# Weight loads of two GEMM stages asked for one strip earlier in GpSimd's program

## The diff under test

Inside the two loops the limit handed to `loads` moves. In the z stage it goes up by two blocks (capped at the stage's end), so that before the add of strip i GpSimd issues what the end of z strip i+1 frees, where it used to issue what the end of strip i-1 frees. In the output projection it goes up by two blocks, one strip, so that before the add of strip o it issues both blocks of strip o+2, once strip o's are used up. The number, order and size of the loads, the four slots and all arithmetic stay as they are.

```diff
         for i in range(NK):
-            loads(NPS + 56 + i + NSLOT)
+            loads(NPS + 56 + min(i + 2, NK) + NSLOT)
             E.wait_ge(act_wrote, ("sqz", i))
...
         first = UNIT[("out", 0, 16, 16)]
         for o in range(NK - 1):
-            loads(first + 2 * o + NSLOT)
+            loads(first + 2 * o + 2 + NSLOT)
             E.wait_ge(act_wrote, ("sq2", o))
```

## The computation

```python
y = y + d_skip[:, None] * xh
y = rmsnorm(y.reshape(b, l, SSD_WIDTH) * jax.nn.silu(z), ssd_norm_w)   # z: 2048 columns of h @ w_in
...
u = jax.nn.silu(layernorm(u, cf_ln_w, cf_ln_b))
out = jnp.concatenate([y.astype(h.dtype), u], axis=-1) @ w_out          # 4096 x 2048
...
xp = xp + m
f, p_ffc = conv_ffn(rmsnorm(xp, norm_ffn_w[i]), p_ffc0, *ffn_w)          # w_up comes next
```

## Baseline

| | |
|---|---|
| time, median of 3 runs | 2534.93 us (2533.44 to 2535.9) |
| the profiled execution's own time | 2539.47 us |
| span of its slowest core (core 4); all cores | 2538.3 us; 2520.8 to 2538.3 us |
| TensorE busy | 2392.3 us, 94% |
| VectorE, ScalarE, GpSimd busy | 49%, 33%, 25% |
| z stage, core 4, 1120 to 1260 us | TensorE busy 128.76 of 140 us, granted clock 0.98 |
| its end and the first output strip, 1260 to 1310 us | TensorE busy 33.03 of 50 us, granted clock 0.86 |
| output projection, 1310 to 1470 us | TensorE busy 159.87 of 160 us, granted clock 1.00 |
| loads `wsl<-w_in`, `wsl<-w_out` | 512 KB each, median 6.2 and 6.3 us from issue to landing |

### Its profile

The page is one execution under the profiler, slowest core; times in us unless marked ns, Lnnn a source line. Parts: engine busy times, 40 slices in busy tenths (PEclk is TensorE's granted clock), DMA queues, the critical chain, the costliest instruction groups (busy, mean ns, idle before and its releaser), DMA issues.

```text
span 2538.3 us, 41748 instructions; the slowest of 8 cores (2520.8 to 2538.3 us)
## 1 busy us (share of the span) xinstructions
PE 2392.3 (94%) x15900; PEld 1495.4 (59%) x15900; DVE 1238.7 (49%) x1693; ACT 845.3 (33%) x1606; POOL 623.6 (25%) x798
## 2 busy tenths in 40 slices
PE   4899999899999999999779998999999999999995
PEld 2576555456555655556446665666666666666663
DVE  3687545554545555537833335644431134432456
ACT  3665545222222222226520002544420034420443
POOL 0000000554554545512221121110101011011223
PEclk9999999999999999999989999999999999999998
DMA  9553365342333332412245444444444544445913
GB/s 215 112 121 60 58 108 82 86 96 67 93 88 70 90 85 71 101 31 51 50 90 115 102 102 79 78 74 73 77 63 70 79 77 73 75 56 80 139 23 141
DMA packets 114085, 215.88 MB, mean 85 GB/s; under 512 B 26400, under 2 KB 63392, under 8 KB 113824
## 3 DMA queue, kind: packets, MB, share of 16 engines
q0 software_dynamic: 44496, 136.02, 32.5%
q1 hardware_dynamic: 69392, 77.18, 10.8%
HBM read 319.53 MB, written 33.04 MB: 139 GB/s over the span
## 4 chain that ended last, share of the span: by engine, by line
PE 85%; DVE 6%; DMA 3%; issue 3%; ACT 2%; POOL 1%; SPq 0%; DVEq 0%; ACTq 0%; POOLq 0%
PE pb L463 56%; PE pb L790 10%; PE pb L683 10%; DMA arena<-xT 1%; PE pb L810 1%; DVE work L1430 1%; DMA o_x<-work 1%; PE pb L623 1%; PE pb L620 1%; POOL work L1685 1%; PE pb L656 1%; DVE arena L1516 1%; PE pb L660 1%; DVE work L1266 1%; PE pb L610 1%
## 5 line engine op out<-in xcount | busy, mean ns | idle before, releaser
L463 PE MATMUL pb<-arena,wsl 128*128 128x363 bf16 (+5 forms) x10080 | 1609.2, 322 | 63.3 <-DMA wsl<-w_in 13.9
L463 PEld LDWEIGHTS pb<-arena,wsl 128*128 128x128 bf16 x10080 | 987.4, 99 | 661.7 <-issue 103.8
L1266 DVE SCALAR_TENSOR_TENSOR work<-work,prm_s 128x1120 f32<-128x1120 bf16 (+2 forms) x304 | 415.8, 1370 | 465.1 <-ACT work L1157 327.2
L790 PE MATMUL pb<-arena,wsl 128*128 128x363 bf16 (+1 forms) x1728 | 266.9, 318 | 0.5 <-DVE arena L1506 0.5
L683 PE MATMUL pb<-arena,work 128*128 128x342 bf16 (+1 forms) x1984 | 249.3, 284 | 5.5 <-DVE work L1378 5.5
L790 PEld LDWEIGHTS pb<-arena,wsl 128*128 128x128 bf16 x1728 | 168.9, 98 | 98.1 <-issue 0.8
L1141 ACT CAST work<-pb 128x364 bf16<-128x364 f32 (+1 forms) x172 | 79.0, 463 | 420.3 <-PE pb L463 404.9
L683 PEld LDWEIGHTS pb<-arena,work 128*128 128x128 bf16 x1984 | 163.1, 98 | 85.8 <-issue 11.9
L1491 DVE TENSOR_TENSOR arena<-arena,pb 128x362 f32<-128x362 f32 (+2 forms) x144 | 75.1, 531 | 228.1 <-PE pb L790 203.6
L1547 POOL DMA_DIRECT2D wsl<-w_up x86 | 45.5, 529 | 490.2 <-PE pb L463 455.2
L1600 POOL TENSOR_TENSOR work<-work,arena 128x512 f32<-128x512 f32 x64 | 76.2, 1190 | 219.9 <-ACT work L1027 197.9
(11 more groups left out here) (212 smaller groups left out, 2151.6 us busy)
## 6 DMA issues: line engine op xcount, KB each, us to landing
wsl<-w_in POOLq DMA_DIRECT2D x92, 512.0 KB, 6.2
wsl<-w_up POOLq DMA_DIRECT2D x86, 512.0 KB, 5.3
work<-st_ssm SPq DMA_DIRECT2D x64, 256.0 KB, 3.3
o_sssm<-work SPq DMA_DIRECT2D x64, 256.0 KB, 2.2
wsl<-w_out POOLq DMA_DIRECT2D x32, 512.0 KB, 6.3
wsl<-w_down POOLq DMA_DIRECT2D x32, 352.0 KB, 4.4
arena<-xT SPq DMA_DIRECT2D x20, 448.0 KB, 8.1
arena<-xT SPq DMA_DIRECT2D x16, 545.0 KB, 3.6
```

The lines of the kernel that those rows point to most:

```text
L463: x = pe.matmul(pb[bank][:, 0:n], lhsT=w[:, k, :], rhs=rhs(k), start=(first and k == 0), stop=(last and k == nk - 1))
L790: x = pe.matmul(pb[b][:, 0:n], lhsT=w[:, k, :], rhs=gv[:, half * nb + k, a:a + n], start=(half == 0 and k == 0), stop=(half == 1 and k == ...
L1266: x = dve.scalar_tensor_tensor(out=dst[:, 0:n], in0=src[:, i:i + n], scalar=w[:, i:i + 1], in1=dst[:, 0:n], op0=ALU.mult, op1=ALU.add)
```

## Forecast, written ahead of the run

TensorE was taken to bound the kernel (94% busy), so the change pays only where it waits for a late-asked block: 2534.9 - 9.9 = 2525.0 us, range 2520.5 to 2530.5.

## Timing with the edit

The edit hardly moved the run time (-0.4%).

The kernel with the change took 2525.74 us (median of 6 runs, 2524.99 to 2526.93). Against runs of the kernel before on the same chips the ratio is 0.996, 95% interval 0.9949 to 0.9971: about 10 us of 2535. All ratios here compare fast runs alone: in some executions the cores of a die ran at a lower clock for longer, and these are left out.

The account below looks back on a forecast made before the run.

Parts of the forecast that it names:

- The place: Step from z stage to output projection: TensorE idles 10.25 us for output strip 0's second block, which GpSimd asked for late.
- What stays of the gap: Ahead of the first oy tile: about 2 us of idleness stay, waiting for ScalarE's last gated strip.
- The slower pace after the gap: First output tiles: matmuls took 191 ns apiece against 161 before the gap; this slower pace was expected to go with it.
- The size per core: Seam into the output projection: core 4 gains about 10.6 us, a core that waited 9.2 us some 8.
- The sum: Whole kernel: 9.9 us taken off 2534.9, giving 2525.0 us.
- The gain reaches the end: After the seam: what follows is bound by TensorE, so the gain should reach the kernel's end.
- 0.4 to 2 us of further waits within the output projection: Output projection itself: only 0.4 to 2 us of waiting remain to be removed.
- The way to no gain: Z stage: issue ahead of the add delays the chain 0.57 us on 16 strips, losing 9.1 us; 0.10 within 0.2%.
- A mis-sized step without effect: Output strip 0's second block: issued once z strip 13 is used, some 25 us sooner, landed by the z stage's end.

## Review

### Why the prediction was right

2525.0 us were forecast and 2525.74 measured, and the mechanism was the one forecast; that the two numbers agree to 0.7 us is in part luck. The main cause: before the change TensorE waited 9.2 to 10.4 us on every core, between the z stage and the output projection, for one 512 KB weight block that GpSimd had asked for only behind an add of squares. With the z loop's change alone the kernel gains as much (0.9966 of the time before); with the output loop's change alone, nothing that can be measured (1.0008); with that block as late as before but waited for only where it is used, as much again, within the interval (0.9965, 0.9939 to 0.9991). Below, a strip is a block of 128 output columns; each output strip has oc tiles, which use the convolution's half, and oy tiles, which use the gated scan's half.

- **The place: right.** Core 4 idled from 1277.98 to 1288.23 us ahead of the first output tile; after the change the last z tile and the first output tile run in one group without idleness.
- **What stays of the gap: right.** The forecast left about 2 us ahead of the first oy tile, for ScalarE's last gated strip. It is 2.03 to 2.05 us on the eight cores, and 0.2 us more stand ahead of the second oc tile.
- **The slower pace after the gap: right, and a quarter of core 4's gain.** The forecast had the first 80 matmuls behind the gap return from 191 ns apiece to 161. The windows of TensorE on core 4 show it: start:end, us, busy us of TensorE, its weight loads, VectorE, ScalarE and GpSimd, granted clock, DMA share, GB/s; first the kernel before, then after.

```profile
1278.00:1288.00 10.00, 0.00 (x0) 0.00 (x0) 2.80 (x2) 7.39 (x9) 7.19 (x5) 0.61 0.39 59
1288.20:1293.00 4.80, 4.77 (x16) 2.38 (x17) 0.00 (x0) 0.00 (x0) 1.13 (x1) 0.50 0.44 84
1293.00:1298.00 5.00, 5.00 (x31) 3.03 (x30) 0.00 (x0) 0.00 (x0) 0.58 (x1) 0.91 0.46 133
1298.00:1303.50 5.50, 5.50 (x37) 3.57 (x36) 0.00 (x0) 0.00 (x0) 0.00 (x0) 1.00 0.67 177
```

```profile
1275.20:1280.00 4.80, 4.80 (x32) 3.03 (x32) 1.63 (x1) 2.42 (x3) 3.81 (x3) 1.00 0.59 88
1280.00:1282.00 2.00, 0.31 (x2) 0.00 (x0) 0.00 (x0) 2.00 (x2) 0.69 (x1) 1.00 0.26 51
1282.40:1287.00 4.60, 4.60 (x31) 2.90 (x32) 0.00 (x0) 0.00 (x0) 1.97 (x2) 1.00 0.14 19
```

  While TensorE stood idle the granted clock fell, the first 16 matmuls after it ran at 0.50 (1.2 GHz), some 300 ns apiece, and the clock came back to 1.00 (2.4 GHz) as work went on. The 80 matmuls took 15.30 us, and 12.8 at the pace after (5.11 us for 32): 2.5 us. After the change the clock holds 1.00 across the 2 us wait. The Trainium skill, "TensorE: Matmul & The Clock Gate", Part 1, says that idleness throttles this engine and activity releases it; the trace agrees, with 0.50 and 1.00.
- **The size per core: right.** About 10.6 us were forecast for core 4 and some 8 for a core that waited 9.2; from the z stage's start to the sums core 4 gained 175.90 - 165.35 = 10.55 us, core 2 gained 173.68 - 165.37 = 8.31, and the mean is 9.2. The sum itself took off 9.9 us, a value between those two cores for which the forecast gave no working; the mean of the eight cores is 0.7 us less, and the time of the slowest core fell by 9.2 us against the three runs forecast from (2534.93 to 2525.74) and by some 10 by the ratio. In that the forecast was lucky.
- **The gain reaches the end: right.** From the f32 sums (L731), which follow the second oy tile, to the end the cores took 1233.2 us before and 1232.8 after, in the mean, so nothing of it is lost behind the seam.
- **0.4 to 2 us of further waits within the output projection, not in the forecast's sum: not to be seen.** Those waits for w_out do vanish, but only some cores had them, and the output loop's change alone gave a ratio of 1.0008 (0.9986 to 1.0029).
- **The way to no gain: it did not come.** It had the load's issue, 0.57 us, hold up the chain of ScalarE, GpSimd and VectorE that paces the z stage, since the issue "now" stands ahead of the add. It stood there before, too: on core 4 before, an add ran from 1247.05 for 2.54 us and the next issue followed at 1249.54; the change only alters which block is issued. In the trace after, the issue follows at once on the add of the strip before (1252.15 + 2.54, then 1254.64), and GpSimd is idle 7.60 us ahead of an add, for ScalarE. A z strip takes as long in both kernels, 10.65 us (1264.69 to 1275.34) before and 10.66 (1259.13 to 1269.79) after.
- **A mis-sized step without effect.** The block was to be asked for some 25 us sooner, when its slot came free. Against the end of the z stage it moved by 21.3 us, from 3.5 us after it to 17.8 us ahead: z strip 13 ended at 1251.1, and GpSimd first waited for the squares of strip 11 and added them (1252.15 + 2.54). Both are more than the load needs (6.0 us in the median after, from issue to landing).
- **What the prediction did not see.** Once the gap is gone the next late block shows. With only the one block asked for sooner, TensorE waited 1.3 to 2.5 us ahead of output strip 1, whose second block GpSimd issued behind the barrier at the end of the stage; timed a second time, this kernel had the ratio 0.997 (0.9946 to 0.9994), the first time 0.999 (0.9947 to 1.0032). The change issues that block from the z loop, on core 4 3.5 us behind the last z tile's end (1275.95 against 1272.4) and not 17.3 us behind it (1295.24 against 1277.98), so the forecast's sum held without naming it, which is luck as well. With the last three calls of the z loop asking one block further, and nothing else, the whole gain was there (0.996, 0.9939 to 0.9982).

### What to carry to other kernels

At a seam between two stages, look at what the first tile of the new stage waits for, block by block, and place each load by the end of its slot's last use and not by a side task of the engine that issues it. Two repairs gained the same here within their intervals: ask sooner (0.996), or wait for a block only where it is used (0.9965). The second left a wait of 1.1 to 2.8 us for the next late block, which shows only when the first is mended, so mend the seam as a whole. The idle TensorE cost its gap and then a stretch at the lower clock (10.25 and 2.5 us on core 4), so price both.

### What the runs showed of the hardware

- **A releaser in the profile can be the wrong one of two.** On three of the eight cores before, the gap of about 10 us was put down to ScalarE's write of the last gated strip (L1076), and on five to the block from w_out. By the code the first output tile does not wait for L1076, and without the wait for the block, with nothing else changed, it followed on the last z tile without a gap on all eight.
- **Issue is not landing.** GpSimd's issue takes 0.57 us, and the tile that waited for the block started 6.7 us after the issue began (1281.49 to 1288.23). The Trainium skill, "Perfetto Trace Analysis", section "DMA Instruction — SWDGE (GPSIMD)", says that such an instruction's end is that of writing descriptors and not that of the data; the trace agrees. In the kernel whose last three calls ask one block further, with two blocks issued back to back (1269.48, both in 1.10 us), the tile that waited for the second started at 1278.33, some 8.3 us after its issue.
- **A lower clock does not need the long gap.** In the second timing of the kernel with one block moved, core 4's last z tile already ran at 0.68 after the usual 2.9 us wait, and the 80 matmuls behind a gap of 0.76 us took 14.28 us; its windows, from the last z tile on:

```profile
1261.40:1265.10 3.70, 3.70 (x16) 1.77 (x16) 1.85 (x2) 2.91 (x4) 0.05 (x1) 0.68 0.91 179
1265.90:1270.00 4.10, 4.09 (x16) 2.09 (x17) 1.62 (x1) 3.33 (x6) 2.69 (x2) 0.56 0.02 4
1270.00:1275.00 5.00, 5.00 (x35) 3.18 (x33) 0.00 (x0) 2.21 (x2) 4.08 (x3) 1.00 0.46 67
```

  Likewise, with the block late as before but waited for only where it is used, the clock fell to 0.50 on six of the eight cores with a wait of 2.0 to 2.8 us ahead of output strip 1, while after the change it holds 1.00 across a wait of 2.04. So here the clock fell around short waits as well, in some executions; what tells them apart was not tried.
